# A decoder layer on eight cores: another order in the opening, small products dealt out, waits of two norms filled

## The chip, the cores and the metric

The kernel runs as one program on the 8 cores of one Trainium2 chip, each core on its own share of the tokens. No core waits for another. The metric is the device time of one execution in microseconds (us), that of the slowest core. The engines of a core are TensorE (PE), VectorE (DVE), ScalarE (ACT), GpSimd (POOL) and SyncE (SP), whose queue issues the DMAs.

## The reference

One layer of a hybrid decoder, with D_MODEL = 1024, D_FF = 2816, in float32:

```
x <- LN1(alpha*x + 0.5*SwiGLU_1(x))     SwiGLU(x) = (silu(x @ w_gate) * (x @ w_up)) @ w_down
x <- LN2(alpha*x + Mix(x))
x <- LN3(alpha*x + 0.5*SwiGLU_2(x))
```

Mix is one input projection whose columns feed two groups side by side, retention (8 heads, a decaying recurrent state per head, group norm, swish gate) and sliding-window attention (window 128, 8 query heads on 2 key heads); their outputs, 512 + 512 columns, go through one output projection. The inputs are a prompt of 1024 tokens and 8 sequences of 8 decode tokens with their states and caches. Outputs are the tokens, the new retention states and the new key and value caches.

## The kernel before

Each core computes FFN1 for 1024 token columns, then norm 1, the mixer, norm 2, FFN2 and norm 3 for what it owns, a prompt chunk of 128 tokens and 16 decode tokens (144 columns).

**FFN1** (lines 340 to 930) goes over 22 tiles of 128 hidden columns. Tokens and weights are split into a high part (fp32r, rounded by ACT) and a low part (the rest, by a subtraction), and each product is high by high, high by low and low by high. The low parts of tokens are made by DVE (`vector_lead` L232, `vector_second` L238 to L245, `vector_low` L257), those of weights by POOL (`split_tile` L633, `split_sums` L639). From tile 2 on, gate and up over both token halves C0 and C1 are made by seven products P1 to P7 of sums of blocks, in the order P1, P6, P7, P2, P5, P4, P3; the sums of a tile's weight blocks are DVE's (`sum_tile`, L862 to L867), those of token blocks are DVE's too (L239, L243, L248, L250, rounded by ACT at L228). P1 waits for POOL's first split of its tile, P6 for the second, which is that of a sum. The first two tiles are made by direct products instead: G0, U0, G1, U1 (gate and up, first and second half of the tokens), 24 matmuls of 128x512 each. `open_first` (L700 to L711) makes G0 and U0 of tile 0 as the first half comes in, in four parts of two k ("leads"); `direct` (L725, L728, L732) makes the others. `product` (L742 to L744) makes P1 to P7.

The order of each engine's work is that in which its block calls the steps (from L2399 on); nothing reorders it. SP issues all loads and stores from one queue. In FFN1 its step(f) waits until tile f - 1 is multiplied (`gu_done`, a count that the last matmul of each product raises), then loads tile f + 1's gate and up (`load_tile` L436, 0.5 MB each) into the buffers of tile f - 1, then waits for that tile's hidden values and stores them (`store_tile` L440), and loads or stores sums for the down products (L449).

**The mixer's end** (`tensor`, L1580 on): 8 products of the output projection (`multiply_out` L1536), the second product into the running state (`add_state` L1308), `retain` (L1504 scores by values, L1513 queries by the state), `turn_retention(1)` (decode tokens, L1525), 24 products of the output projection, `turn_retention(0)` (the prompt chunk), `end_products` (new states, L1322 and L1326, 24 products of 64x64). DVE makes the group norm from retain's result (L1863 to L1880) and the gate (`mx_mix`, L1848) from each turned part; `ret_gated[1]` and `ret_gated[0]` count them. `tensor_last` goes on with the output projection by column chunk, which needs both, and with norm 2's sums (L2095 to L2112).

**FFN2** (L2264 gate and up, L2272 down) goes over 22 tiles with weights from SP; its first tile takes the normed chunks `f_x` one by one from DVE (L2061) and ACT (L2071). Its `tensor` begins with a wait for ACT's copy of the prompt state (`kv_own_copied`). **Norm 3** sums by TensorE (L2014), squares on ACT (L2026), sums these (L2031).

The calls of the SP block in the opening, before:

```
ffn1.sync_early(sp, 0)
load.sync_lead(sp, 0)
ffn1.sync_early(sp, 1)
for n in range(1, LEADS):
    load.sync_lead(sp, n)
load.sync_second(sp)
ffn1.sync_second_tile(sp)
load.sync_small(sp)
ffn1.sync(sp)
```

Of the kernel before, what the change touches and what calls it, by code (L numbers as in the profile page):

```python
# [353 lines left out]
def ffn_stage(core, buffers, w_in, h_rows, h_sums_rows, d_sums_rows, rows_in, acc, wait_high, wait_x, lead_free, norm):  # L354
# [9 lines left out]
    gu_hi, gu_lo, sums_done = sem("gu_hi"), sem("gu_lo"), sem("sums_done")  # L364
    gu_done, silu_done = sem("gu_done"), sem("silu_done")
# [11 lines left out]
    DIRECT = {"G0": 1, "U0": 3, "G1": 4, "U1": 7}  # L377
    DIRECT_STEP = {"G0": 1, "U0": 2, "G1": 1, "U1": 3}
# [37 lines left out]
    def weights_of(f, j):  # L416
        return w_in[f, :, j, :]
# [13 lines left out]
    def sync_early(sp, j):  # L431
        sp.dma_start(flat(b_.gate0) if j == GATE else flat(b_.w_raw[0][UP]), weights_of(0, j)).then_inc(staged[0][j], 16)
# [134 lines left out]
    def scalar_early(act, j):  # L567
        round_tile(act, 0, 0, j, 0)

    def first_silu(act, f, c):  # L570
# [4 lines left out]
           .then_inc(silu_done, 1 if c else 2)  # L575
# [113 lines left out]
    def open_first(pe):  # L689
# [4 lines left out]
        for n in range(LEADS):  # L694
            ks = range(step * n, step * n + step)
            for j in (GATE, UP):
                pe.wait_ge(gu_hi, 2 * j + 2)
# [3 lines left out]
            pe.wait_ge(gu_lo, 2)  # L701
# [5 lines left out]
        mm.then_inc(gu_done, DIRECT_STEP["G0"])  # L707
# [332 lines left out]
class Mixer:  # L1040


    def __init__(self, core, i, o, at, x_split, small, eps, norm, ffn):
# [59 lines left out]
        for name, width in TABLE_PARTS:  # L1103
# [39 lines left out]
            "ret_turned1", "ret_turned0", "ends_done", "projected", "projected", "projected"))  # L1143
# [168 lines left out]
    def end_products(self, pe):  # L1312

        pe.wait_ge(self.k_seq_scaled, PASSES * SEQS)

        pe.wait_ge(self.gn[0], self.GN_STEPS)
        pe.wait_ge(self.ret_gated[1], 1)
        for h in range(2):
            d = slice(HD * h, HD * h + HD)
            for pair in range(PAIRS):  # L1320
                c = slice(HD * (2 * pair + h), HD * (2 * pair + h) + HD)
                pe.matmul(self.core.banks[0][d, HD * pair:HD * pair + HD], self.k_two[:, 0, c], self.v_two[:, 0, c],  # L1322
                          start=True, stop=True)
                for s in range(SEQS):
                    e = HD * (SEQS * pair + s)
                    mm = pe.matmul(self.core.banks[3][d, e:e + HD], self.k_seq[:, s, c], self.v_two[:, 1, c], start=True, stop=True)  # L1326
        mm.then_inc(self.tensor_steps.semaphore, 1)
# [166 lines left out]
    def retain(self, pe):  # L1494
# [1127 lines left out]
```

## Time and profile before

| what | us |
|---|---|
| three runs | 990.96, 992.66, 993.45 (median 992.66) |
| the profiled execution | 991.56 |
| its span on core 5, the core of the profile | 990.0 |
| spans of the eight cores | 986.7 to 990.0 |
| PE busy | 959.3 (97% of the span) |
| DVE, POOL, ACT busy | 491.1, 420.2, 286.1 |

The span of a core runs from its first instruction to its last; the time of the execution has some more around it, so the two stand side by side in the table. Busy times of engines overlap. The granted clock is the clock of TensorE in a stretch as a share of 2.4 GHz; at 0.50 it is at its lower level, 1.2 GHz. In rows of a timeline the first number is the start in us from the span's start, the second the duration, and what stands in square brackets the time for which the engine was idle just before and what ended it.

### The profile page before, as it was taken

The page shows a single profiled execution, that of the slowest core. Times are in us where ns is not written, and L with a number is a line of the kernel's source. Part 1 is how long each engine was busy: PE and PEld are TensorE (multiplying, and loading weights), DVE is VectorE, ACT ScalarE, POOL GpSimd, SP SyncE. Part 2 cuts the span into 40 slices and gives each one's busy share as a digit, 9 for nine tenths or more (in the row PEclk, how much of TensorE's full clock was granted, in tenths as well). Part 3 has the DMA queues.
Part 4 walks back from the last instruction along what each step waited for, and adds up shares of the span by engine and source line. Part 5 has one row for each costly group of instructions (what it writes and reads, how often), then busy time and mean ns, then how long its engine had stood idle before and what let it go on. Part 6 is the DMA issues. An engine that isn't in the chain of part 4 may idle for free.

```text
span 990.0 us, 13961 instructions; the slowest of 8 cores (986.7 to 990.0 us)
## 1 busy us (share of the span) xinstructions
PE 959.3 (97%) x5158; PEld 822.8 (83%) x5158; DVE 491.1 (50%) x560; ACT 286.1 (29%) x376; POOL 420.2 (42%) x189
## 2 busy tenths in 40 slices
PE   5999999999999999999999999999999999999996
PEld 4788888888888888887888888878898889999995
DVE  3975775765865756749294382476132214200003
ACT  4522323323233233234433353233133111100002
POOL 2486766766775775749475384200240000000000
PEclk9999999999999999999999999999999998899999
DMA  8343544535445445499975875003574029577700
GB/s 258 108 150 110 213 149 146 208 124 180 174 145 191 152 167 192 149 261 286 304 222 194 253 222 170 1 1 107 188 236 145 1 95 327 189 277 274 260 1 24
DMA packets 47912, 169.60 MB, mean 171 GB/s; under 512 B 4319, under 2 KB 4967, under 8 KB 41959
## 3 DMA queue, kind: packets, MB, share of 16 engines
q1 hardware_dynamic: 47847, 168.72, 51.2%
q8 instruction: 43, 0.70, 0.3%
q14 instruction: 22, 0.18, 0.1%
HBM read 134.82 MB, written 33.88 MB: 170 GB/s over the span
## 4 chain that ended last, share of the span: by engine, by line
PE 94%; DVE 2%; DMA 2%; issue 1%; ACT 1%; SPq 0%; POOL 0%; DVEq 0%; ACTq 0%; POOLq 0%
PE bank L744 13%; PE bank L743 13%; PE bank L742 13%; PE bank L2264 9%; PE bank L821 6%; PE bank L822 6%; PE bank L823 6%; PE bank L2272 4%; PE bank L1360 3%; PE bank L1287 3%; PE bank L1289 3%; PE bank L1288 3%; PE bank L1536 2%; DMA x_raw<-x_in 2%; PE bank L732 1%
## 5 line engine op out<-in xcount | busy, mean ns | idle before, releaser
L633 POOL TENSOR_TENSOR f_w_low<-f_w_raw,f_w_hi 128x1024 fp32r<-128x1024 f32 x43 | 113.4, 2638 | 132.1 <-DVE f_s_raw L867 111.9
L683 POOL TENSOR_TENSOR f_right_low<-f_right_raw,f_right_hi 128x1024 fp32r<-128x1024 f32 x35 | 101.9, 2926 | 63.2 <-ACT f_right_hi L537 63.2
L821 PE MATMUL bank<-f_right_hi,f_left_hi 128*128 128x512 f32 x280 | 109.0, 389 | 0.8 <-POOL f_right_low L683 0.8
L823 PE MATMUL bank<-f_right_low,f_left_hi 128*128 128x512 f32 x280 | 108.9, 389 | 0.0
L822 PE MATMUL bank<-f_right_hi,f_left_low 128*128 128x512 f32 x280 | 108.9, 389 | 0.0
L639 POOL TENSOR_TENSOR f_s_low<-f_s_raw,f_s_hi 128x1024 fp32r<-128x1024 f32 x40 | 106.0, 2650 | 0.0
L2264 PE MATMUL bank<-f_x,f_w 128*128 128x144 f32 x704 | 92.6, 292 | 3.2 <-DVE f_x L2061 3.2
L2264 PEld LDWEIGHTS bank<-f_x,f_w 128*128 128x128 f32 x704 | 90.6, 195 | 3.4 <-issue 3.4
L683 DVE TENSOR_TENSOR f_left_low<-f_left_raw,f_left_hi 128x1024 fp32r<-128x1024 f32 x35 | 74.2, 2151 | 28.2 <-ACT f_left_hi L537 28.2
L2325 DVE TENSOR_TENSOR f_h<-bank,f_silu 128x144 f32<-128x144 f32 x22 | 6.8, 308 | 118.9 <-PE bank L2264 114.9
L821 PEld LDWEIGHTS bank<-f_right_hi,f_left_hi 128*128 128x128 f32 x280 | 52.6, 188 | 12.1 <-issue 1.2
L742 PE MATMUL bank<-x_split,f_w_hi 128*128 128x512 f32 x160 | 62.2, 389 | 0.0
L743 PE MATMUL bank<-x_split,f_w_hi 128*128 128x512 f32 x160 | 62.2, 389 | 0.0
L744 PE MATMUL bank<-x_split,f_w_low 128*128 128x512 f32 x160 | 62.2, 389 | 0.0
L742 PE MATMUL bank<-f_extra_hi,f_s_hi 128*128 128x512 f32 x160 | 62.2, 389 | 0.0
L743 PE MATMUL bank<-f_extra_low,f_s_hi 128*128 128x512 f32 x160 | 62.2, 389 | 0.0
L744 PE MATMUL bank<-f_extra_hi,f_s_low 128*128 128x512 f32 x160 | 62.2, 389 | 0.0
L742 PE MATMUL bank<-x_split,f_s_hi 128*128 128x512 f32 x160 | 62.2, 389 | 0.0
L743 PE MATMUL bank<-x_split,f_s_hi 128*128 128x512 f32 x160 | 62.2, 389 | 0.0
L744 PE MATMUL bank<-x_split,f_s_low 128*128 128x512 f32 x160 | 62.2, 389 | 0.0
L823 PEld LDWEIGHTS bank<-f_right_low,f_left_hi 128*128 128x128 f32 x280 | 52.6, 188 | 11.0
L822 PEld LDWEIGHTS bank<-f_right_hi,f_left_low 128*128 128x128 f32 x280 | 52.6, 188 | 10.7
(308 smaller groups left out, 1904.6 us busy)
## 6 DMA issues: line engine op xcount, KB each, us to landing
f_w<-ffn_in SPq DMA_DIRECT2D x22, 1536.0 KB, 7.9
f_w_raw<-ffn_in SPq DMA_DIRECT2D x43, 512.0 KB, 4.6
h_rows<-f_h_full SPq DMA_DIRECT2D x22, 512.0 KB, 3.4
f_d_sums<-ffn_in SPq DMA_DIRECT2D x10, 1024.0 KB, 7.4
d_sums_rows<-f_d_sums SPq DMA_DIRECT2D x10, 1024.0 KB, 4.1
h_sums_rows<-f_h_sums SPq DMA_DIRECT2D x10, 1024.0 KB, 6.4
f_left_raw<-h_sums_rows SPq DMA_DIRECT2D x20, 512.0 KB, 4.8
f_right_raw<-d_sums_rows SPq DMA_DIRECT2D x20, 512.0 KB, 6.7
```

The lines of the kernel that those rows point to most:

```text
L633: pool.tensor_tensor(flat(b_.w_lo[s][j]), flat(raw), flat(b_.w_hi[s][j]).bitcast(F32), SUB)\
L639: pool.tensor_tensor(b_.s_lo[s][:, x, :, :], b_.s_raw[s][:, x, :, :], b_.s_hi[s][:, x, :, :].bitcast(F32), SUB)\
L683: engine.tensor_tensor(b_.lo[slot][j][:, :, :], b_.raw[slot][j][:, :, :], b_.hi[slot][j][:, :, :].bitcast(F32), SUB)\
L742: pe.matmul(out, hi[k], x_hi[k], start=first and k == 0, stop=False, skip_group_check=not first)
L743: pe.matmul(out, hi[k], x_lo[k], start=False, stop=False, skip_group_check=not first)
L744: mm = pe.matmul(out, lo[k], x_hi[k], start=False, stop=k == last, skip_group_check=not first)
L821: pe.matmul(out, h_hi[:, g, m], w_h[:, g, :], start=first and g == 0, stop=False, skip_group_check=name in MORE)
L822: pe.matmul(out, h_lo[:, g, m], w_h[:, g, :], start=False, stop=False, skip_group_check=name in MORE)
L823: mm = pe.matmul(out, h_hi[:, g, m], w_l[:, g, :], start=False, stop=last and g == 1, skip_group_check=name in MORE)
L1287: pe.matmul(out, self.xh[:, k, x], self.kv_hi[:, k, :], start=k == 0, stop=False)
L2264: mm = pe.matmul(self.sums(f, j), self.raw[s][:, j, k, :], self.x[:, k, :], start=k == 0, stop=k == KT - 1)
L2272: mm = pe.matmul(feature_chunk(self.core, c), self.raw[f % SLOTS][:, DOWN, c, :], self.h[f % 2][:, :], start=first, stop=first or f == FT ...
```

## The change

Four things are changed.

1. **Opening.** SP issues lead n and then part n of tile 0's gate and up weights (128x256 each, 0.125 MB) for n = 0 to 3, then tile 1's weights, then the second half of the tokens. ACT rounds and POOL splits tile 0's weights in these eight parts. TensorE makes G0 and U0 of tile 0, G0 and U0 of tile 1, then G1 and U1 of tile 0, G1 and U1 of tile 1. The counts of `gu_done` follow this order. DVE and ACT get an order to match: among others, the hidden values of the first half of tile 1 are multiplied before the token sums, and those of the second half of tile 0 before tile 2's weight sums.
2. **Mixer's end.** The 24 products of the output projection are dealt out between the parts of `retain` and the end products, which are split into `end_own` (now in bank 5) and `end_decode`; `turn_retention(0)` comes last. The wait for `kv_own_copied` moves from FFN2's `tensor` to `tensor_last`.
3. **Norm 2's wait.** `work_on` gives TensorE 12 products of constants (float32, 128x128x128, into bank 1) ahead of FFN2's first product.
4. **Norm 3's wait.** 6 such products ahead of the sums of squares.

```diff
     def vector_second(dve):
         b12, b22 = x_raw[:, LOW_K, C1], x_raw[:, HIGH_K, C1]
+        dve.wait_ge(second_loaded[0], 16)
+        dve.tensor_tensor(ex_raw[0][:, :, :], b12, lead[:, LOW_K, :], ALU.subtract).then_inc(summed, 1)
         dve.wait_ge(hi_done, LEADS + 1)
         dve.tensor_tensor(buffers.b12_lo[:, :, :], b12, buffers.b12_hi[:, :, :].bitcast(F32), ALU.subtract).then_inc(lo_done, 1)
-        dve.tensor_tensor(ex_raw[0][:, :, :], b12, lead[:, LOW_K, :], ALU.subtract).then_inc(summed, 1)
...
-    DIRECT = {"G0": 1, "U0": 3, "G1": 4, "U1": 7}
-    DIRECT_STEP = {"G0": 1, "U0": 2, "G1": 1, "U1": 3}
+    DIRECT = ({"G0": 1, "U0": 2, "G1": 5, "U1": 7}, {"G0": 3, "U0": 4, "G1": 10, "U1": 14})
+    DIRECT_STEP = ({"G0": 1, "U0": 1, "G1": 1, "U1": 2}, {"G0": 1, "U0": 1, "G1": 3, "U1": 4})
...
-    def sync_early(sp, j):
-        sp.dma_start(flat(b_.gate0) if j == GATE else flat(b_.w_raw[0][UP]), weights_of(0, j)).then_inc(staged[0][j], 16)
+    def sync_early(sp, n):
+        for j in (GATE, UP):
+            part = weights_of(0, j).rearrange("p (k n) -> p k n", k=KT)[:, lead_k(n), :]
+            sp.dma_start(first_raw(j)[:, lead_k(n), :], part).then_inc(first_in[n][j], 16)
...
-        sp.wait_ge(h_done, HALVES * f + HALVES)
+        sp.wait_ge(h_done, FIRST_H[f] if f < DIRECT_TILES else HALVES * f + HALVES)
...
     def gpsimd_early(pool):
-        split_tile(pool, 0, 0, GATE)
-        split_tile(pool, 0, 0, UP)
+        for n in range(LEADS):
+            for j in (GATE, UP):
+                high, low, count = early_part(n, j)
+                pool.wait_ge(high, count)
+                pool.tensor_tensor(b_.w_lo[0][j][:, lead_k(n), :], first_raw(j)[:, lead_k(n), :],
+                                   b_.w_hi[0][j][:, lead_k(n), :].bitcast(F32), SUB).then_inc(low, 4 if low is gu_lo else 1)
...
         open_first(pe)
-        for name in ("G1", "U1"):
-            direct(pe, 0, name)
-        for name in DIRECT:
-            direct(pe, 1, name)
+        for f, names in ((1, ("G0", "U0")), (0, ("G1", "U1")), (1, ("G1", "U1"))):
+            for name in names:
+                direct(pe, f, name)
...
-        for c in range(KT):
-            self.multiply_out(pe, PAIRS, c)
+        chunks = [(k, c) for k in range(PAIRS, KT) for c in range(KT)]
+
+        def project(count):
+            for _ in range(count):
+                self.multiply_out(pe, *chunks.pop(0))
+
+        project(KT)
         self.add_state(pe, 1, TILES - 1)
-        self.retain(pe)
+        project(3)
+        self.retain(pe, project)
+        project(1)
         self.turn_retention(pe, 1)
-        for k in range(PAIRS + 1, KT):
-            for c in range(KT):
-                self.multiply_out(pe, k, c)
+        pe.wait_ge(self.k_seq_scaled, PASSES * SEQS)
+        for h in range(2):
+            for pair in range(0, PAIRS, 2):
+                self.end_own(pe, h, (pair, pair + 1))
+                project(1)
+        pe.wait_ge(self.ret_gated[1], 1)
+        for h in range(2):
+            for pair in range(PAIRS):
+                self.end_decode(pe, h, (pair,))
+                if chunks:
+                    project(1)
+        project(len(chunks))
         self.turn_retention(pe, 0)
-        self.end_products(pe)
...
+    def work_on(self, pe, times):
+
+        for _ in range(times):
+            pe.matmul(self.core.banks[1][:, 0:P], self.minus_mean, self.minus_share, start=True, stop=True)
+
...
     def tensor(self, pe):
-        pe.wait_ge(*self.mix.scalar_steps.done("kv_own_copied"))
+        self.work_on(pe, 12)
...
         self.norm3.sum(pe, n)
+        self.work_on(pe, 6)
...
         def _(sp):
-            ffn1.sync_early(sp, 0)
-            load.sync_lead(sp, 0)
-            ffn1.sync_early(sp, 1)
-            for n in range(1, LEADS):
+            for n in range(LEADS):
                 load.sync_lead(sp, n)
+                ffn1.sync_early(sp, n)
+            ffn1.sync_second_tile(sp)
             load.sync_second(sp)
-            ffn1.sync_second_tile(sp)
             load.sync_small(sp)
             ffn1.sync(sp)
...
             for n in range(LEADS):
                 load.vector_lead(dve, n)
+            ffn1.first_multiply(dve, 0, 0)
             load.vector_second(dve)
-            ffn1.first_multiply(dve, 0, 0)
+            ffn1.first_multiply(dve, 1, 0)
             load.vector_sums(dve)
-            ffn1.first_multiply(dve, 0, 1)
             load.vector_low(dve, 2)
             load.vector_low(dve, 1)
+            ffn1.first_multiply(dve, 0, 1)
             ffn1.first_sums(dve)
-            ffn1.first_multiply(dve, 1, 0)
             load.vector_low(dve, 0)
             load.vector_low(dve, 3)
             ffn1.first_multiply(dve, 1, 1)
```

VectorE around tile 2's weight sums (`f_s_raw`). Before, with the multiplication of hidden values (L874) between the sums and the two low parts of token sums (`f_extra_low`):

```order
L874 TENSOR_TENSOR f_h_full<-bank,f_h_full 128x512
L257 TENSOR_TENSOR f_extra_low<-f_extra_raw,f_extra_hi_54 128x2048
L257 TENSOR_TENSOR x_split<-x_raw,x_split 128x4x512
L862 TENSOR_TENSOR f_s_raw<-f_w_raw 128x512
L863 TENSOR_TENSOR f_s_raw<-f_w_raw 128x512
L865 TENSOR_TENSOR f_s_raw<-f_s_raw,f_w_raw 128x512
L867 TENSOR_TENSOR f_s_raw<-f_w_raw,f_s_raw 128x512
L874 TENSOR_TENSOR f_h_full<-bank,f_h_full 128x512
L257 TENSOR_TENSOR f_extra_low<-f_extra_raw,f_extra_hi_53 128x2048
L257 TENSOR_TENSOR f_extra_low<-f_extra_raw,f_extra_hi_55 128x2048
```

The same place with the change (the lines are those of the changed file: L904 is the multiplication, L892 to L897 the sums, L258 the low parts):

```order
L258 TENSOR_TENSOR f_extra_low<-f_extra_raw,f_extra_hi_54 128x2048
L258 TENSOR_TENSOR x_split<-x_raw,x_split 128x4x512
L904 TENSOR_TENSOR f_h_full<-bank,f_h_full 128x512
L892 TENSOR_TENSOR f_s_raw<-f_w_raw 128x512
L893 TENSOR_TENSOR f_s_raw<-f_w_raw 128x512
L895 TENSOR_TENSOR f_s_raw<-f_s_raw,f_w_raw 128x512
L897 TENSOR_TENSOR f_s_raw<-f_w_raw,f_s_raw 128x512
L258 TENSOR_TENSOR f_extra_low<-f_extra_raw,f_extra_hi_53 128x2048
L258 TENSOR_TENSOR f_extra_low<-f_extra_raw,f_extra_hi_55 128x2048
L904 TENSOR_TENSOR f_h_full<-bank,f_h_full 128x512
```

The low parts of the extra sums, low(0) and low(3), now follow the weight sums directly.

TensorE at the mixer's end, from the second `add_state` on, before:

```order
L1308 MATMUL bank<-mx_kv_turn 64x64 x4
L1504 MATMUL bank<-mx_v_two,mx_p_ret 128x64 x8
L1513 MATMUL bank<-mx_state_start,mx_tables 128x64 x8
L1525 MATMUL bank<-small,mx_sq_dec 128x16 x4
L1536 MATMUL bank<-mx_mix,mx_wo_149 128x144 x8
L1536 MATMUL bank<-mx_mix,mx_wo_150 128x144 x8
L1536 MATMUL bank<-mx_mix,mx_wo_151 128x144 x8
L1525 MATMUL bank<-small,mx_o_tok 128x128 x4
```

With the change the same stretch begins like this (L1338 is `add_state`, L1571 the output projection, L1538 and L1548 `retain`, L1560 a turn, L1347 `end_own`):

```order
L1338 MATMUL bank<-mx_kv_turn 64x64 x4
L1571 MATMUL bank<-mx_mix,mx_wo_149 128x144 x3
L1538 MATMUL bank<-mx_v_two,mx_p_ret 128x64 x4
L1571 MATMUL bank<-mx_mix,mx_wo_149 128x144 x2
L1538 MATMUL bank<-mx_v_two,mx_p_ret 128x64 x4
L1571 MATMUL bank<-mx_mix,mx_wo_149 128x144 x2
L1548 MATMUL bank<-mx_state_start,mx_tables 128x64 x4
L1571 MATMUL bank<-mx_mix,mx_wo_149 128x144
L1571 MATMUL bank<-mx_mix,mx_wo_150 128x144
L1548 MATMUL bank<-mx_state_start,mx_tables 128x64 x4
L1571 MATMUL bank<-mx_mix,mx_wo_150 128x144
L1560 MATMUL bank<-small,mx_sq_dec 128x16 x4
```

And it ends like this (L1359 is `end_decode`, the second L1560 is `turn_retention(0)`):

```order
L1571 MATMUL bank<-mx_mix,mx_wo_151 128x144
L1359 MATMUL bank<-mx_v_two,mx_k_seq 64x64 x2
L1571 MATMUL bank<-mx_mix,mx_wo_151 128x144 x3
L1560 MATMUL bank<-small,mx_o_tok 128x128 x4
L1571 MATMUL bank<-mx_mix,mx_wo_152 128x144
```

The output projection's products now stand between the small ones, and nothing but the next product that needs it stands behind the turn of the prompt chunk.

## Rows read from the trace of the kernel before

**Rows 1.** The page's chain that ended last: shares of the span by engine.

```profile
PE 94%; DVE 2%; DMA 2%; issue 1%; ACT 1%; SPq 0%; POOL 0%; DVEq 0%; ACTq 0%; POOLq 0%
```

**Rows 2.** Span and mean granted clock by core, two of the eight.

```profile
core 0: 989.1 us, clock 0.993
...
core 5: 990.0 us, clock 0.991
```

**Rows 3.** Timeline of core 5, opening; xN: several instructions in one row.

```profile
15.19 1.06 ACT L212 ACTIVATE x_split<-lead 128x1024 fp32r<-128x1024 f32 x1 [0.67 <-DMA lead<-x_in]
...
22.61 1.07 PE L725 MATMUL bank<-f_b_hi,f_w_hi 128*128 128x512 f32 x4
...
37.52 1.98 PE L725 MATMUL bank<-x_split,f_w_hi 128*128 128x512 f32 x8
...
37.76 0.80 SPq L436 DMA_DIRECT2D f_w_raw<-ffn_in  x2
...
42.96 1.98 PE L725 MATMUL bank<-x_split,f_w_hi 128*128 128x512 f32 x8
...
44.70 0.68 DVE L862 TENSOR_TENSOR f_s_raw<-f_w_raw 128x512 f32<-128x512 f32 x1
...
47.52 2.41 POOL L633 TENSOR_TENSOR f_w_low<-f_w_raw,f_w_hi 128x1024 fp32r<-128x1024 f32 x1 [7.10 <-DVE f_s_raw L867]
...
49.88 4.45 POOL L639 TENSOR_TENSOR f_s_low<-f_s_raw,f_s_hi 128x1024 fp32r<-128x1024 f32 x1
...
59.51 0.80 SPq L436 DMA_DIRECT2D f_w_raw<-ffn_in  x2
...
62.00 0.39 PE L742 MATMUL bank<-f_extra_hi,f_s_hi 128*128 128x512 f32 x1
...
65.56 1.06 ACT L541 ACTIVATE f_w_hi<-f_w_raw 128x1024 fp32r<-128x1024 f32 x1 [0.55 <-DMA f_w_raw<-ffn_in]
```

**Rows 4.** Windows of core 5: busy of each engine, PEclk, DMA share, GB/s.

```profile
7.00:15.00 8.00, 5.12 (x15) 3.73 (x16) 3.09 (x3) 4.24 (x4) 4.42 (x2) 1.00 0.99 301
...
16.00:23.00 7.00, 7.00 (x32) 5.79 (x31) 2.65 (x2) 2.66 (x3) 0.00 (x0) 1.00 1.02 326
```

**Rows 5.** Timeline of core 4, opening.

```profile
38.83 0.81 SPq L436 DMA_DIRECT2D f_w_raw<-ffn_in  x2
...
47.51 0.69 DVE L862 TENSOR_TENSOR f_s_raw<-f_w_raw 128x512 f32<-128x512 f32 x1 [3.27 <-DMA f_w_raw<-ffn_in]
```

**Rows 6.** Timeline of core 0: P6 of tile 2 begins.

```profile
63.65 0.39 PE L742 MATMUL bank<-f_extra_hi,f_s_hi 128*128 128x512 f32 x1
```

**Rows 7.** Timeline of core 0, the mixer's end.

```profile
813.91 0.46 PE L1308 MATMUL bank<-mx_kv_turn 128*64 128x64 f32 x8
...
818.66 0.69 DVE L1863 TENSOR_REDUCE mx_gn_st<-bank 128x8 f32<-128x512 f32 x1 [3.87 <-PE bank L1513]
...
821.64 0.21 DVE L1848 TENSOR_TENSOR mx_mix<-bank,mx_gate 128x64 f32<-128x64 f32 x1
...
825.66 0.69 DVE L1848 TENSOR_TENSOR mx_mix<-bank,mx_gate 128x512 f32<-128x512 f32 x1 [2.43 <-PE bank L1525]
...
828.11 1.12 PE L1536 MATMUL bank<-mx_mix,mx_wo 128*128 128x144 f32 x7
```

**Rows 8.** Window of core 5, the mixer's end; columns as in rows 4.

```profile
815.30:822.10 6.80, 6.80 (x31) 6.64 (x32) 3.78 (x7) 0.30 (x1) 0.00 (x0) 0.50 1.02 328
```

**Rows 9.** Timeline of core 0, FFN2's start.

```profile
842.54 10.81 PE L2264 MATMUL bank<-f_x,f_w 128*128 128x144 f32 x64 [3.17 <-DVE f_x L2061]
...
845.02 0.88 DVE L2061 TENSOR_SCALAR f_x<-f_z,small 128x144 f32<-128x144 f32 x3
...
853.19 2.12 PE L2272 MATMUL bank<-f_h,f_w 128*128 128x144 f32 x16
```

**Rows 10.** Window of core 0, FFN2's first products; columns as in rows 4.

```profile
842.00:849.30 7.30, 6.76 (x33) 6.79 (x34) 3.55 (x9) 1.82 (x5) 0.00 (x0) 0.58 1.00 342
```

**Rows 11.** Timeline of core 5, norm 3.

```profile
980.18 2.20 PE L2031 MATMUL bank<-f_squares,minus_mean 128*128 128x144 f32 x16 [1.58 <-ACT f_squares L2026]
```

More of the change, by code:

```diff
@@ L364, in ffn_stage @@
     gu_hi, gu_lo, sums_done = sem("gu_hi"), sem("gu_lo"), sem("sums_done")
+    first_hi, first_lo = sem("first_hi"), sem("first_lo")
+    first_in = [[sem(f"first_in{n}{j}") for j in range(2)] for n in range(LEADS)]
     gu_done, silu_done = sem("gu_done"), sem("silu_done")
@@ L565, in silu_second, with early_part, scalar_early @@
         act.activation(h_full[:, s, C1], b_.u2[:, :], ACT.Silu).then_inc(silu_done, 1)
-    def scalar_early(act, j):
-        round_tile(act, 0, 0, j, 0)
+    def early_part(n, j):
+        last = n == LEADS - 1 and j == UP
+        return (gu_hi, gu_lo, 4) if last else (first_hi, first_lo, 2 * n + j + 1)
+    def scalar_early(act, n):
+        for j in (GATE, UP):
+            act.wait_ge(first_in[n][j], 16)
+            high, _, count = early_part(n, j)
+            act.activation(b_.w_hi[0][j][:, lead_k(n), :], first_raw(j)[:, lead_k(n), :], ACT.Copy)\
+               .then_inc(high, 4 if high is gu_hi else 1)
     def first_silu(act, f, c):
@@ L696, in open_first @@
             for j in (GATE, UP):
-                pe.wait_ge(gu_hi, 2 * j + 2)
+                high, _, count = early_part(n, j)
+                pe.wait_ge(high, count)
                 for k in ks:
@@ L1310, in add_state, with end_own, end_decode @@
         mm.then_inc(self.state_added, 1)
[L1312 to L1327, printed above, removed]
+    def end_own(self, pe, h, pairs):
+        d = slice(HD * h, HD * h + HD)
+        for pair in pairs:
+            c = slice(HD * (2 * pair + h), HD * (2 * pair + h) + HD)
+            mm = pe.matmul(self.core.banks[5][d, HD * pair:HD * pair + HD], self.k_two[:, 0, c], self.v_two[:, 0, c],
+                           start=True, stop=True)
+        if h == 1 and pair == PAIRS - 1:
+            mm.then_inc(self.tensor_steps.semaphore, 1)
+    def end_decode(self, pe, h, pairs):
+        d = slice(HD * h, HD * h + HD)
+        for pair in pairs:
+            c = slice(HD * (2 * pair + h), HD * (2 * pair + h) + HD)
+            for s in range(SEQS):
+                e = HD * (SEQS * pair + s)
+                mm = pe.matmul(self.core.banks[3][d, e:e + HD], self.k_seq[:, s, c], self.v_two[:, 1, c], start=True, stop=True)
+        if h == 1 and pair == PAIRS - 1:
+            mm.then_inc(self.tensor_steps.semaphore, 1)
     def turn_keys(self, pe, ps, done):
@@ L1492, in turn_decode_attention, with retain @@
             .then_inc(self.tensor_steps.semaphore, 1)
-    def retain(self, pe):
+    def retain(self, pe, project):
         pe.wait_ge(self.masked, 2)
@@ L1673, in copy_own_state @@
     def copy_own_state(self, act):
-        act.wait_ge(*self.tensor_steps.done("ends_done"))
-        act.activation(self.kv_own[:, :, :].rearrange("p t e -> p (t e)"), self.core.banks[0][:, 0:PAIRS * HD], ACT.Copy)\
+        act.wait_ge(*self.tensor_steps.done("own_ended"))
+        act.activation(self.kv_own[:, :, :].rearrange("p t e -> p (t e)"), self.core.banks[5][:, 0:PAIRS * HD], ACT.Copy)\
             .then_inc(self.scalar_steps.semaphore, 1)
@@ L2230, in sync @@
             self.load(sp, f)
+        sp.wait_ge(*mix.tensor_steps.done("ends_done"))
         sp.wait_ge(mix.ret_gated[0], 1)
-        sp.wait_ge(*mix.tensor_steps.done("ends_done"))
         self.load(sp, SLOTS - 1)
@@ L2427, in _ @@
             load.scalar_first(act)
-            ffn1.scalar_early(act, 0)
-            load.scalar_lead(act, 0)
-            ffn1.scalar_early(act, 1)
-            for n in range(1, LEADS):
+            for n in range(LEADS):
                 load.scalar_lead(act, n)
+                ffn1.scalar_early(act, n)
+            ffn1.second_weights(act)
+            ffn1.first_silu(act, 0, 0)
             load.scalar_second(act, 0)
-            ffn1.first_silu(act, 0, 0)
             load.scalar_second(act, 1)
+            ffn1.first_silu(act, 1, 0)
             load.scalar_sum(act, 0)
             load.scalar_sum(act, 1)
-            ffn1.second_weights(act)
             ffn1.first_silu(act, 0, 1)
```

35 lines of the change are left out of this document (23 added, 12 removed).

## Prediction

> **What bounds the kernel now.** The chain that ended last is TensorE for 94% [rows 1], so I look for places where TensorE waits or runs at half clock. The spans by core come next: core 5, on which the profile stands, and core 0 are 0.9 us apart [rows 2], and the end is the slowest core's, so I add up both. The profiled execution took 991.56 us, 1.56 above core 5's span; that is 1.1 below the median, 992.66. By the timeline three stretches are touched.
>
> Opening, core 5 [rows 3]: a direct product (24 fp32r matmuls) takes 5.44 us (37.52 to 42.96, G0 and U0 of tile 1), open_first ends where G1 begins, at 22.61, and P6 of tile 2 begins at 62.00. P1 is four k of 0.68, 2.72 us, so it begins at 59.28. Of the 36.67 us between, six products are 32.6; 4.0 are waits for the second half of the tokens. From P6 on FFN1 is a row of products without waits, so I measure the opening by P6's start.
>
> Mixer's end: on core 0 the stretch from add_state to tensor_last's first product takes 14.20 us at full clock [rows 7]; core 5 spends 6.8 us of it at a granted clock of 0.50, 1.2 GHz [rows 8], so it loses 3.4.
>
> FFN2's start: TensorE is idle 3.17 us behind norm2, and then the first 64 matmul instructions take 10.65 us to the down products [rows 9], with the clock at 0.58 in the mean [rows 10]. The tail of norm3 has a wait of 1.58 us [rows 11].
>
> **The opening, part by part.** SP now brings 3 MB (four leads, eight 0.125 MB weight parts) where the last lead stood before: that one began its rounding at 15.19 [rows 3]. The weight parts have rows of 1 KB. No row has a price for such rows; the nearest are leads (2 KB rows) at 301 GB/s and x_raw (4 KB rows) at 326 [rows 4]. On 16 engines a 2 KB packet then takes 0.109 us and a 4 KB one 0.201: 0.017 of overhead, and the 768 packets that the weights now have more (1024 of 1 KB for 256 of 4 KB) cost 0.8 us. SP also issues twelve DMAs where six stood; I take 1.0 for both, bounds 0 and 2: the last part lands at 16.2. Behind it stand ACT's roundings of the fourth lead and two parts, DVE's and POOL's low parts; G0 ends at 19.3, and U0's last 16 matmuls (two thirds of 5.44) at 22.9. On the weights' rows the Trainium skill, "DMA: Bandwidth & Descriptors", section Specifications, speaks for the change: from 512 B a transfer runs at full rate. By that the last part would land at 15.2 and the 22.9 be 21.9.
>
> Then six products run without a wait: tile 1's G0 and U0 cover 10.9 us, in which the second half lands and is rounded. The four waits' us are gained: the direct products end at 55.5.
>
> But tile 2 does not move with them. SP loads it at tile 0's U1, which before had four products behind it (21.8 us) and now has two (10.9). The issue comes at 22.9 + 4 x 5.44 = 44.7, 6.9 later than at 37.76. From there, by rows 3: the load takes 6.05 (tile 3: 59.51 to the rounding of its second half at 65.56, released by the DMA); DVE's four sums to POOL's start 2.8 (44.70 to 47.52); so T = 53.5. P1 needs POOL's gate low part, P6 the first sum's. POOL's split takes 2.41 when DVE is quiet and 4.45 beside a DVE subtraction [rows 3]. In the new order DVE's low(0) and low(3) stand right behind the sums. DVE starts its next instruction as the last one ends, POOL began 0.1 after it; so DVE goes first and both of POOL's splits take 4.45: P1 at 58.0, P6 at 53.5 + 8.9 + 0.3 = 62.7. TensorE waits 2.5 us between 55.5 and P1. The 4.0 us gained go there: **+0.7** on core 5 (62.00), and on core 0 62.9 against 63.65 [rows 6], **-0.75**. Bounds for the load: 5 and 8.7 (core 4's 38.83 to 47.51, whose releaser is the DMA [rows 5]). P7 to P3 follow 2.72 apart, and POOL, 4.45 apart, stays ahead of P5 and P4.
>
> The rule that speaks against this: the Trainium skill, "SBUF — State Buffer", section SBUF: two separate sides, says that of a DVE instruction with two SBUF inputs and a GpSimd one, whoever starts first has the shared port pair for its whole length and the other is fully blocked. The 4.45 against 2.41 agrees; by the rule each blocked split pays one whole subtraction. A model of split bandwidth would give the same 8.9, but not the rival below.
>
> **Mixer's end.** The work is the same: 24 projections, retain, the end products, two turns. At full clock it is core 0's 14.20 less 0.4 of issue gaps. Two waits are uncovered. ret_gated[1] comes 3.2 us after DVE's first reduce (818.66 to 821.85 [rows 7]); between retain's end, 0.2 before that reduce, and the wait stand turn_retention(1) (0.4), five projections (two such instructions, 0.245, each) and eight end_own products (a third of the end products' 2.8), 2.55 us, so TensorE waits 0.8. ret_gated[0] follows turn_retention(0), which is now the last: 0.69 of DVE [rows 7] and 0.35 of hand-offs, 1.0; before, 2.8 us of end products covered it. Sum 15.7. Core 0: **+1.5**. Core 5: with projections dealt in between the small products I take it that no drop comes: 3.4 - 1.5 = **-1.9**. Unknown is what a mix does to the clock: bounds none and 6.8 us at half.
>
> **FFN2's start.** The 24 instructions of work_on, at some 0.11 us, are 2.6 us and lie in the wait of 3.17; no engine waits for bank 1. If they ran at half clock, 5.3 us, they would be 2.1 late. If they keep the clock at 2.4 GHz, 64 instructions at 0.1225 (sixteen of the same shape take 2.12 with the last one's tail [rows 9]) are 7.84, and f_x's last chunks (845.02 + 0.88, 3.4 after the first product [rows 9]) leave the last k's four products, 0.5, and the second tile's 3.9: 7.8 as well, to which I add 0.3 for hand-offs: 8.1. Core 0: **-2.5**; core 5 about the same. Ends: 0 and -2.8. The six before norm3's squares (1.3 us) lie in its wait of 1.58 [rows 11]: 0.
>
> **The sum.** Core 0: 989.1 - 0.75 + 1.5 - 2.5 = 987.35. Core 5: 990.0 + 0.7 - 1.9 - 2.5 = 986.3. Core 0 is the last; with 1.56 around it **988.9 us**, 2.7 below the profiled execution and 3.8, or 0.38%, below the median.
>
> **The rivals.**
> A (forecast), 0.47: as above. Loads a little longer or shorter give 987 to 991.
> B, the wait for tile 2 shrinks, 0.22: POOL takes the pair first, or the load comes nearer to 5 us, since the store and the down sums that followed it directly now come later. Then the first split is 2.41 and P6 comes 2.0 earlier: 986.9; both together reach 985. For it: SP's later traffic; against: 0.1 us between the two starts.
> C, slower, 0.13: tile 2's chain is late. With core 4's load of 8.7 (+2.65) and an open_first that ends at 23.9 (+1.0, the 1 KB rows at their upper bound), TensorE waits 5 us, and a P1 at half clock behind that (5.4 us where POOL's pace leaves 4.5) adds 0.9: P6 comes 4.55 later, 993.5. It decides from P6 past 66.7 on core 0, where 992.66 is reached; a half-clock P6 too would make it 996. For it: core 4's row [rows 5]; against: tile 3's 6.05.
> D, the small products drop the clock all the same, 0.18: the tail at 1.2 GHz for 6.8 us costs 3.4 less the 0.8 wait, 991.5; FFN2's first products at half clock behind work_on, 991.4; both, 994. That is the change not doing what its waits' filling is for. For it: in core 5's stretch at half clock TensorE was busy all through [rows 8], so a filled wait alone need not hold the clock.
>
> **How the numbers follow.** A measurement of this kernel tells 0.3%, 3 us, from no change: faster means under 989.7, slower above 995.6. A lies around 988.9, somewhat over half of it below 989.7 (0.27); with nearly all of B 0.48. The rest of A, most of D and half of C are within: 0.42. The rest, C with half clock and D with a slow opening, 0.10. The range reaches from B at 985.0 to C at 993.8; A alone would be 987 to 991.
>
> **What would show it.** Tile 2's load issue near 44.7 and P6 near 62.7 on core 5, a TensorE wait of 2 to 3 us ahead of P1 released by POOL, none between 23 and 55; POOL's splits of tile 2 at 4.45 beside DVE's two subtractions; a granted clock of 1.0 from the mixer's end through FFN2's first tile, with waits of 0.8 and 1.0 us released by DVE. Wrong would make it: a P6 under 61 or over 65, a clock of 0.5 in either stretch, or cores that differ by more than 2 us.

## The result, and the profile after

The change makes the kernel slower: 1002.58, 1003.30 and 1004.73 us against a median of 992.96 before, a ratio of 1.0109 with a 95% interval of 1.0091 to 1.0126. Forecast were 988.9 us and a range up to 993.8. Some executions were disturbed, with a lower clock on several cores; every time and row here is of undisturbed ones (one each for e5, e6 and e8, two each for f1 and f2), and as the group of e5 to e8 held none of the kernel before, its times are set beside the medians of the other groups, 991.6 to 993.0.

Spans and clocks by core, four of the eight, beside [rows 2]:

```profile
core 1: 1003.2 us, clock 0.985
core 2: 990.5 us, clock 0.998
...
core 4: 1002.1 us, clock 0.987
core 5: 995.9 us, clock 0.993
```

Two cores end 6 to 13 us behind the others and have a lower clock; core 2 is 1.0 us from where it was (989.5). So there are two questions: what every core pays, and what cores 1 and 4 pay besides.

The opening, core 1, beside [rows 3]:

```profile
15.37 1.47 POOL L673 TENSOR_TENSOR f_w_low<-f_gate,f_w_hi 128x256 fp32r<-128x256 f32 x1 [1.87 <-ACT f_w_hi L593]
...
17.16 0.40 ACT L593 ACTIVATE f_w_hi<-f_w_raw 128x256 fp32r<-128x256 f32 x1
...
24.02 1.98 PE L756 MATMUL bank<-x_split,f_w_hi 128*128 128x512 f32 x8
...
46.02 0.82 SPq L449 DMA_DIRECT2D f_w_raw<-ffn_in  x2
...
52.64 0.69 DVE L892 TENSOR_TENSOR f_s_raw<-f_w_raw 128x512 f32<-128x512 f32 x1 [4.37 <-DMA f_w_raw<-ffn_in]
...
55.25 6.63 DVE L258 TENSOR_TENSOR f_extra_low<-f_extra_raw,f_extra_hi 128x2048 fp32r<-128x2048 f32 x2
...
55.48 4.26 POOL L659 TENSOR_TENSOR f_w_low<-f_w_raw,f_w_hi 128x1024 fp32r<-128x1024 f32 x1 [30.73 <-DVE f_s_raw L897]
```

```profile
59.70 4.42 POOL L665 TENSOR_TENSOR f_s_low<-f_s_raw,f_s_hi 128x1024 fp32r<-128x1024 f32 x1
...
59.88 0.47 PE L773 MATMUL bank<-x_split,f_w_hi 128*128 128x512 f32 x1 [3.06 <-POOL f_w_low L659]
...
64.26 0.47 PE L773 MATMUL bank<-f_extra_hi,f_s_hi 128*128 128x512 f32 x1 [1.42 <-POOL f_s_low L665]
```

The fourth part of the up weights is rounded at 17.16. POOL's 128x256 splits take 0.73 alone and 1.47 beside DVE's lead subtractions, but they hold TensorE little: its waits in open_first are 2.02 us for ACT's roundings and 0.14 for POOL on this core (for POOL 0 to 1.0 on the eight). open_first ends at 24.02 (23.1 to 25.0 on the eight cores; before, 22.5 to 24.5). Six products then run without a gap; tile 2 is loaded at 46.02, with two products to go, and arrives 6.6 us later. DVE's two low parts start at 55.25, POOL at 55.48, and both POOL splits last 4.3 and 4.4: TensorE waits 3.06 us at P1 and 1.42 at P6, both released by POOL. P6 begins at 64.26; over the cores at 61.8 to 66.4, 64.0 in the mean, where before had 62.9. Behind it DVE is late as well: in tile 2's last product TensorE waits for one of its parts.

```profile
79.06 0.47 PE L773 MATMUL bank<-x_split,f_s_hi 128*128 128x512 f32 x1 [0.92 <-DVE f_part L928]
```

On four cores the wait at P1 is followed by a stretch at 1.2 GHz; core 5, a window as in [rows 4]:

```profile
61.00:66.40 5.40, 5.29 (x13) 4.17 (x14) 5.30 (x4) 0.00 (x0) 5.40 (x2) 0.50 0.60 237
```

From P6 to the mixer's second add_state the cores need 0.8 to 2.8 us more than before.

The mixer's end on core 2, at full clock all the way (L1338 add_state, L1359 end_decode, L1571 the projection, L1560 the turn that comes last), beside [rows 7]:

```profile
812.44 0.46 PE L1338 MATMUL bank<-mx_kv_turn 128*64 128x64 f32 x8
...
822.89 0.51 PE L1571 MATMUL bank<-mx_mix,mx_wo 128*128 128x144 f32 x2
...
823.34 0.45 PE L1359 MATMUL bank<-mx_v_two,mx_k_seq 128*64 128x64 f32 x4
...
823.71 0.51 PE L1571 MATMUL bank<-mx_mix,mx_wo 128*128 128x144 f32 x2
...
830.27 0.60 PE L1560 MATMUL bank<-small,mx_o_tok 128*128 128x128 f32 x4
...
832.06 4.16 PE L1571 MATMUL bank<-mx_mix,mx_wo 128*128 128x144 f32 x32 [1.19 <-DVE mx_mix L1899]
```

From add_state to tensor_last's first product it takes 19.62 us, and on the six cores at full clock 19.62 to 19.66. A round of four end_decode instructions and two projection instructions starts every 0.82 us (822.89 to 823.71); the same six instructions took some 0.48 before (48 instructions of the end products in 2.8, and 0.245 for one projection of two). At ret_gated[1] nobody waits; behind the last turn the wait is 1.19.

The same place on core 1:

```profile
815.27 0.46 PE L1338 MATMUL bank<-mx_kv_turn 128*64 128x64 f32 x8
...
828.66 0.69 PE L1359 MATMUL bank<-mx_v_two,mx_k_seq 128*64 128x64 f32 x4
...
829.28 0.85 PE L1571 MATMUL bank<-mx_mix,mx_wo 128*128 128x144 f32 x2
...
830.06 0.69 PE L1359 MATMUL bank<-mx_v_two,mx_k_seq 128*64 128x64 f32 x4
...
842.93 5.90 PE L1571 MATMUL bank<-mx_mix,mx_wo 128*128 128x144 f32 x32 [1.19 <-DVE mx_mix L1899]
```

```profile
822.50:846.00 23.50, 22.31 (x98) 17.40 (x98) 6.07 (x16) 0.68 (x2) 0.00 (x0) 0.50 1.00 326
```

The round now takes 1.40 us, the stretch 27.66 (27.65 on core 4). The clock fell at 822.5 and stood at 0.50 for 23.5 us, with TensorE busy for 22.3 of them. Before, such a core had 6.8 us of it [rows 8] and 17.4 in all.

FFN2's start on core 2 (L2302 is work_on), beside [rows 9]:

```profile
843.14 2.84 PE L2302 MATMUL bank<-minus_share,minus_mean 128*128 128x128 f32 x24
...
846.47 0.73 PE L2320 MATMUL bank<-f_x,f_w 128*128 128x144 f32 x4 [0.49 <-DVE f_x L2112]
...
854.92 2.12 PE L2328 MATMUL bank<-f_h,f_w 128*128 128x144 f32 x16
```

work_on takes 2.84 us, the wait left ahead of the first product is 0.49, and the down products follow 8.45 us after it, on all eight cores (9.3 to 10.8 before). Ahead of norm 3's squares 0.25 of the 1.58 us of waiting is left, and the squares start when they did: nothing gained there.

On core 1 the account is: P6 0.8 later, 1.4 more up to add_state, the stretch 10.25 longer (17.41 before), 1.7 more of half clock in tensor_last, 0.9 less at FFN2's start: 13.3, for spans of 990.0 and 1003.2.

### The profile page after: what moved, and what is told of

Same layout as the page of the kernel before. It is cut to its first block, busy times and chain, and to the rows that moved or that the text cites. A ratio compares the mean times of both kernels' runs of the same rounds, so it can differ in the third digit from the quotient of the medians.

```text
span 1003.2 us, 14063 instructions; the slowest of 8 cores (990.5 to 1003.2 us)
## 1 busy us (share of the span) xinstructions
PE 974.2 (97%) x5194; PEld 830.6 (83%) x5194; DVE 495.9 (49%) x560; ACT 285.7 (28%) x382; POOL 421.5 (42%) x195
## 4 chain that ended last, share of the span: by engine, by line
PE 91%; DVE 3%; issue 2%; DMA 2%; POOL 0%; ACT 0%; SPq 0%; DVEq 0%; ACTq 0%; POOLq 0%
PE bank L773 12%; PE bank L774 12%; PE bank L775 12%; PE bank L2320 9%; PE bank L851 6%; PE bank L853 6%; PE bank L852 6%; PE bank L2328 4%; PE bank L1394 3%; PE bank L1317 3%; PE bank L1319 3%; PE bank L1318 3%; PE bank L1571 3%; DMA f_w_raw<-ffn_in 2%; PE bank L763 1%
## 5 line engine op out<-in xcount | busy, mean ns | idle before, releaser
L659 POOL TENSOR_TENSOR f_w_low<-f_w_raw,f_w_hi 128x1024 fp32r<-128x1024 f32 x42 | 107.3, 2555 | 130.5 <-DVE f_s_raw L897 130.4
L713 POOL TENSOR_TENSOR f_right_low<-f_right_raw,f_right_hi 128x1024 fp32r<-128x1024 f32 x35 | 102.4, 2939 | 62.7 <-ACT f_right_hi L550 62.6
L2320 PE MATMUL bank<-f_x,f_w 128*128 128x144 f32 x704 | 90.0, 286 | 0.7 <-DVE f_x L2112 0.5
L2320 PEld LDWEIGHTS bank<-f_x,f_w 128*128 128x128 f32 x704 | 87.8, 190 | 1.1 <-issue 1.1
L713 DVE TENSOR_TENSOR f_left_low<-f_left_raw,f_left_hi 128x1024 fp32r<-128x1024 f32 x35 | 76.6, 2223 | 22.3 <-ACT f_left_hi L550 22.3
```

The costliest lines, as they stand in the source:

```text
L659: pool.tensor_tensor(flat(b_.w_lo[s][j]), flat(raw), flat(b_.w_hi[s][j]).bitcast(F32), SUB)\
L713: engine.tensor_tensor(b_.lo[slot][j][:, :, :], b_.raw[slot][j][:, :, :], b_.hi[slot][j][:, :, :].bitcast(F32), SUB)\
L2320: mm = pe.matmul(self.sums(f, j), self.raw[s][:, j, k, :], self.x[:, k, :], start=k == 0, stop=k == KT - 1)
```

## The experiments

**Each part alone.** Theory S was that the fine dealing costs at every switch between a projection and a small product, and that a drop of the clock lasts as long as the mix. Rival O was that the opening is behind it all, through later transfers or a lower clock further on.

e1 takes the change and puts the mixer's end back:

```diff
-        project(3)
-        self.retain(pe, project)
...
+        self.retain(pe)
+        self.turn_retention(pe, 1)
+        for k in range(PAIRS + 1, KT):
+            for c in range(KT):
+                self.multiply_out(pe, k, c)
         self.turn_retention(pe, 0)
+        self.end_products(pe)
```

> The change with the mixer's end put back as before. Theory S (dealing the projections out costs time at each switch between large and small products, 19.6 us from add_state to tensor_last's first product where before took 14.2 at full clock; a clock drop in it then lasts as long as the mix): the stretch is back at 14.2 us at full clock or 17.4 with a drop, and the time is 990 to 994.5, no more than 0.2% from before, since the opening costs 1 to 3 us and norm 2's wait gives 1 to 2.4 back. Rival O (the opening is what costs, through later transfers or a lower clock later on): 1000 or more still.

Measured: 993.91, ratio 1.0022 (1.0011 to 1.0033). The stretch is back at 14.19 us on the two cores at full clock and 15.9 to 17.4 on the six with a drop. That rules rival O out.

e2 is the kernel before with the new mixer's end alone (the hunks of Mixer's methods as in the change, nothing else).

> The kernel before with only the mixer's end dealt out. Theory S: 19.6 us for the stretch on cores at full clock and some 27.7 on a core whose clock drops; the slowest core then has 996 to 1004 us. The prediction's pricing (15.7 us, waits of 0.8 and 1.0 and no price for a switch): 991 to 993, about as before. Rival O: as before.

Measured: 1002.09, ratio 1.0083 (1.0048 to 1.0117). In the profiled execution five cores have 19.62 to 19.63 us, three have 27.4 to 27.5. One of those, core 7 (L1308 is add_state, L1541 the projection):

```profile
813.83 0.46 PE L1308 MATMUL bank<-mx_kv_turn 128*64 128x64 f32 x8
...
841.33 4.87 PE L1541 MATMUL bank<-mx_mix,mx_wo 128*128 128x144 f32 x22 [1.19 <-DVE mx_mix L1869]
```

The dealing alone makes both the 19.6 and the 27.5. The seven runs tell the two apart: five lie at 1001.92 to 1004.92, and in each of them at least one core has a mean clock of 0.982 to 0.984; in the other two, 993.91 and 994.76, no core is under 0.994. So the price of the rounds alone is about 2 us against the 992.28 of the kernel before, and a long drop on a core adds some 8.

e3 is the kernel before with work_on at both places.

```diff
         pe.wait_ge(*self.mix.scalar_steps.done("kv_own_copied"))
+        self.work_on(pe, 12)
...
         self.norm3.sum(pe, n)
+        self.work_on(pe, 6)
```

> The kernel before with only the filled waits of norm 2 and norm 3. FFN2's first two tiles take 8.4 us instead of 9.3 to 10.8 on every core, and the time is 0.9 to 2.4 us shorter, 990.5 to 992 (0.998 to 0.999). If the filling only moves the drop of the clock to a later stretch: the 8.4 is there, but the time is as before, 993.

Measured: 990.44, ratio 0.9984 (0.9974 to 0.9995); FFN2's start takes 8.44 to 8.45 us on all cores. In the profile of the kernel before each of the eight cores has a stretch at 1.2 GHz there, in that of e3 none. Core 0, a window as in [rows 10]:

```profile
839.10:846.40 7.30, 6.57 (x51) 6.34 (x51) 3.86 (x10) 2.10 (x5) 0.00 (x0) 1.00 1.01 351
```

e4 is the kernel before with the new opening alone.

> The kernel before with only the new opening. From the trace of the change: P6 of tile 2 begins at 61.8 to 66.4 instead of 62.0 to 63.7, 1 us later in the mean and up to 4 on one core, and 1 to 1.8 us more are lost up to the mixer. Theory S: 994 to 997, 0.1 to 0.4% slower. The prediction's sum for this part: 0 to -0.75, 992 to 993.

Measured: 994.77, ratio 1.0029 (1.0017 to 1.0041); P6 at 61.5 to 66.3.

**What a switch costs.** e5 takes e2 and makes the groups of the end products twice as large:

```diff
-            for pair in range(0, PAIRS, 2):
-                self.end_own(pe, h, (pair, pair + 1))
-                project(1)
+            self.end_own(pe, h, range(PAIRS))
+            project(2)
...
-            for pair in range(PAIRS):
-                self.end_decode(pe, h, (pair,))
-                if chunks:
-                    project(1)
+            for pair in range(0, PAIRS, 2):
+                self.end_decode(pe, h, (pair, pair + 1))
+                project(2)
```

> The kernel before with the mixer's end dealt out as in the change, but the end products in 6 groups of twice the size (4 own + 2 projections, twice; 8 decode + 2 projections, four times) instead of 12. Theory S (each change from a projection to a small product costs some 0.2 us): 6 switches fewer, 1.2 us less: 18.4 us from add_state to tensor_last's first product at full clock instead of 19.6. If the time lies in something else that the change brought there (the bank of end_own, the turn that comes last, a slower product), the 19.6 stays. A core whose clock drops still has 25 us or more.

Measured: 17.70 to 17.73 us on seven cores, none of these with a drop, and 994.74. Core 6 had a drop, with 19.07 and not the 25 or more that I had expected. Core 1, with L1329 end_decode:

```profile
810.98 0.46 PE L1308 MATMUL bank<-mx_kv_turn 128*64 128x64 f32 x8
...
821.92 0.76 PE L1541 MATMUL bank<-mx_mix,mx_wo 128*128 128x144 f32 x4
...
822.61 0.68 PE L1329 MATMUL bank<-mx_v_two,mx_k_seq 128*64 128x64 f32 x8
...
823.22 0.76 PE L1541 MATMUL bank<-mx_mix,mx_wo 128*128 128x144 f32 x4
...
828.68 3.55 PE L1541 MATMUL bank<-mx_mix,mx_wo 128*128 128x144 f32 x27 [1.19 <-DVE mx_mix L1867]
```

A round of twice the work takes 1.30 (821.92 to 823.22) and not 2 x 0.82: six rounds fewer saved 1.9 us, 0.32 each, more than the 0.2 that I had expected.

g1 deals eight projections out behind the eight products of retain's first part, whose tile is 128x128 like the projection's:

```diff
                           start=h == 0 and t == 0, stop=True, skip_group_check=h > 0 or t > 0)
+                self.multiply_out(pe, PAIRS + 1, PAIRS * h + t)
...
-        for k in range(PAIRS + 1, KT):
+        for k in range(PAIRS + 2, KT):
```

> The kernel before with 8 of the 24 projections dealt out one by one behind the 8 products of retain's first part, whose weight tile is 128x128 as the projection's is (those of the end products are 128x64). Theory T (the price of a switch belongs to products whose tile differs from the projection's: in the change's trace the groups behind retain's first part show hardly any): 8 switches cost under 0.8 us in all, 14.2 to 15.0 us at full clock. Theory S in its plain form (any switch costs some 0.3 us): 16.5 us or more. Whether a fine mix here holds the clock is open: 0.50 on some cores would say that only blocks do.

Measured: 14.79 us on the three cores at full clock, 990.92, ratio 0.9986 (0.9974 to 0.9998). Core 1 (L1504 retain's first part, L1537 the projection):

```profile
813.66 0.46 PE L1308 MATMUL bank<-mx_kv_turn 128*64 128x64 f32 x8
...
815.26 0.46 PE L1537 MATMUL bank<-mx_mix,mx_wo 128*128 128x144 f32 x2
...
815.56 0.33 PE L1504 MATMUL bank<-mx_v_two,mx_p_ret 128*128 128x64 f32 x2
...
815.73 0.46 PE L1537 MATMUL bank<-mx_mix,mx_wo 128*128 128x144 f32 x2
...
825.13 0.63 PE L1526 MATMUL bank<-small,mx_o_tok 128*128 128x128 f32 x4 [0.35 <-DVE mx_o_tok L1881]
...
828.45 3.82 PE L1537 MATMUL bank<-mx_mix,mx_wo 128*128 128x144 f32 x29
```

A round takes 0.47 us, no more than its four instructions do without the mixing (16 of L1504 and 48 of the projection gave 0.12 each before), and 0.35 of the 0.6 over 14.2 is a new wait of the last turn for DVE. So a switch as such costs nothing here; the price was seen in rounds with products of a 128x64 tile. That it is the tile, and not another trait of these products, was argued from these rows and not tried alone. By the Trainium skill, "TensorEngine Tiling (Array Packing)", section Key Properties, changing the tiling mode drains TensorE, while a change of tile alone does not. The two rows agree with it: a round between 128x128 and 128x64 goes over twice and pays 0.32, a round within 128x128 pays nothing. Five cores had a drop, and with it 15.9 us.

**Blocks.** e6 is the kernel before with three blocks of four projections between the small products:

```diff
         self.add_state(pe, 1, TILES - 1)
+        for c in range(4):
+            self.multiply_out(pe, PAIRS + 1, c)
         self.retain(pe)
-        self.turn_retention(pe, 1)
-        for k in range(PAIRS + 1, KT):
-            for c in range(KT):
-                self.multiply_out(pe, k, c)
+        for c in range(4):
+            self.multiply_out(pe, PAIRS + 2, c)
+        self.turn_retention(pe, 1)
...
+        for c in range(4, KT):
+            self.multiply_out(pe, PAIRS + 1, c)
         pe.wait_ge(self.state_copied, 2)
```

> The kernel before with its mixer's end in the old order, but 12 of the 24 projections put in three blocks of 4 (ahead of retain, between its two parts, behind it). Theory S: three switches more, so 14.8 us at full clock instead of 14.2. If large products between the small ones hold the clock at all, no core drops, and the slowest core gains up to 2.6 us; if not, some cores show 0.50 as before and have 18 us.

Measured: 14.79 to 14.80 us on all eight cores, none with a drop, and 990.84. Core 5 (L1538 the projection):

```profile
813.96 0.46 PE L1308 MATMUL bank<-mx_kv_turn 128*64 128x64 f32 x8
...
818.29 2.32 PE L1515 MATMUL bank<-mx_state_start,mx_tables 64*128 64x64 f32 x16
...
828.75 3.45 PE L1538 MATMUL bank<-mx_mix,mx_wo 128*128 128x144 f32 x26
```

**The opening.** e7 is e4 with only G0 of tile 1 ahead of tile 0's second half:

```diff
-        for f, names in ((1, ("G0", "U0")), (0, ("G1", "U1")), (1, ("G1", "U1"))):
+        for f, names in ((1, ("G0",)), (0, ("G1", "U1")), (1, ("U0", "G1", "U1"))):
...
-            ffn1.first_multiply(dve, 1, 0)
             load.vector_sums(dve)
...
             ffn1.first_sums(dve)
+            ffn1.first_multiply(dve, 1, 0)
             load.vector_low(dve, 0)
```

(the counts of gu_done and h_done follow).

> The new opening alone, but with only G0 of tile 1 drawn ahead of tile 0's G1 and U1 (then U0, G1, U1 of tile 1), and the multiplication of tile 1's first half back between tile 2's sums and the low parts. Theory L (the opening loses because tile 2 is loaded when only two products are left): the load is issued at 41 instead of 46, four products cover it, TensorE doesn't wait for POOL at P1, and P6 begins at 59.5 to 61.5, 2 to 4 us earlier than in e4_opening_alone and 1 to 3 earlier than before; 989.5 to 992. If instead the 1 KB parts and the later end of open_first are what cost, it stays at 994 to 995.

Measured: 990.94, 991.06 and 992.55. P6 at 58.1 to 60.2 on seven cores; on one, where the load was issued at 43.8, at 62.6. Core 4:

```profile
41.13 0.82 SPq L449 DMA_DIRECT2D f_w_raw<-ffn_in  x2
...
50.26 2.41 POOL L659 TENSOR_TENSOR f_w_low<-f_w_raw,f_w_hi 128x1024 fp32r<-128x1024 f32 x1 [25.11 <-DVE f_s_raw L897]
...
57.20 0.39 PE L773 MATMUL bank<-x_split,f_w_hi 128*128 128x512 f32 x1
...
59.92 0.39 PE L773 MATMUL bank<-f_extra_hi,f_s_hi 128*128 128x512 f32 x1
```

From 41.13 there are three products left (I had expected four), 16.3 us, and P1 begins at 57.20 without a wait. The 1 KB parts are the same as in e4, so they are not what cost there. e7 changes two things, the issue of tile 2 and the place of one multiplication, by which POOL starts its first split ahead of DVE's low parts and needs 2.41 for it. The issue is enough by itself on this core, by an estimate from the rows: with the change's 4.26 and 4.42 the splits would be done at 54.5 and 58.9, still ahead of P1 and P6.

e8 is e4 with one wait more on VectorE:

```diff
         sum_tile(dve, 2, 0, 1)
+        dve.wait_ge(gu_lo, 4 * DIRECT_TILES + 2)
```

> The new opening alone, with one wait more on VectorE: behind tile 2's sums it waits until POOL has made the first two splits of tile 2, and only then makes low(0) and low(3). Theory X (POOL is blocked by one whole subtraction per split, as the trace of the change shows with 4.26 and 4.42): the splits take 2.4 each, P1 comes 2 us and P6 4 us earlier after the sums, and the time is 2 to 4 us below e4_opening_alone: 991 to 993. If the splits are slow for another reason they stay at 4.4, and the time is that of e4_opening_alone or later, 995 or more, since low(0) and low(3) come later.

Measured: 998.26, slower than e4. Core 2:

```profile
53.14 2.41 POOL L659 TENSOR_TENSOR f_w_low<-f_w_raw,f_w_hi 128x1024 fp32r<-128x1024 f32 x1 [29.35 <-DVE f_s_raw L897]
...
55.50 2.40 POOL L665 TENSOR_TENSOR f_s_low<-f_s_raw,f_s_hi 128x1024 fp32r<-128x1024 f32 x1
...
58.08 8.72 DVE L258 TENSOR_TENSOR f_extra_low<-f_extra_raw,f_extra_hi 128x2048 fp32r<-128x2048 f32 x2 [5.08 <-POOL f_s_low L665]
...
75.29 0.77 PE L773 MATMUL bank<-f_extra_hi,f_w_hi 128*128 128x512 f32 x1 [5.67 <-DVE f_part L922]
```

The splits take 2.41 and 2.40, and P6 comes at 58.6 to 62.5, 3.5 us earlier than in e4 in the mean. But the two subtractions are now made beside POOL's later splits (8.72 for both), DVE reaches its parts late, and TensorE waits 5.67 us further on; from P6 to add_state 757 to 759 us go by, where e4 had 750 to 753. The splits were slow for the reason given, but the blocked time only changed its place, and the 991 to 993 that I had expected did not come.

**Put together.** f1 is e3 with the blocks of e6; f2 is that with the opening of e7.

> The kernel before with the filled waits and with the mixer's end in three blocks of four projections (as in e6_coarse). If the blocks hold the clock (no drop on any of the 8 cores in e6_coarse) and cost 0.6 us: the stretch takes 14.8 us on all cores, FFN2's start 8.4, no granted clock of 0.50 from 805 to 990, and the slowest core comes to 985 to 987 us of span, 986.5 to 988.5 in all, 0.4 to 0.6% faster than before. If e6_coarse was luck, some cores show 18 us there, and the time is that of e3_norms_alone, 990.5.

> The same, and the opening of e7_one_ahead with it. Its P6 came at 58.1 to 62.6 where before has 62.0 to 63.7: 2 to 3 us less than f1_coarse_norms on most cores, 983 to 987, 0.6 to 0.9% faster than before. If a core's load of tile 2 is late again (issue at 43.8 on one core of e7_one_ahead), the slowest core keeps nothing of it, and the time is that of f1_coarse_norms.

Measured: f1 989.19 and 989.64, f2 986.78 and 987.80, where the kernel before had 991.27 to 992.81; for f2 a ratio of 0.9954 (0.9925 to 0.9982). f1 came 0.7 and 1.1 us above what I expected, f2 at the upper end and 0.8 above it. In f1 the stretch takes 14.79 and FFN2's start 8.45 on every core, with the clock at 1.00 from one to the other, as on core 2:

```profile
805.00:860.00 55.00, 53.67 (x442) 50.62 (x441) 19.17 (x45) 8.14 (x20) 0.00 (x0) 1.00 0.78 266
```

f2 is the fastest version here, 0.46% under the kernel before by two runs against three.

## Why the prediction was wrong

1. **"The work is the same ... Sum 15.7"** is the step that failed first. I took the durations of the projections and of the small products from rows in which each kind ran among its own, and gave a change from one to the other no price. It has one of 0.32 us a round with the end products (e5), 3.9 for the twelve rounds. With the last wait of 1.2 and some 0.3 around retain's parts that makes 19.62 us at full clock out of 14.20. It is 3.9 above the sum, and by itself takes the gain away: 988.9 would be 992.8. The sum was loose besides: its terms, 13.8, 0.8 and 1.0, make 15.6, and the 0.4 taken off for issue gaps was not there to take, as TensorE is busy for 14.05 of core 0's 14.20. The rows of before already named the two tiles, 128*64 and 128*128, and I had not read them for it.
2. **"I take it that no drop comes"** failed on two cores of eight, three in e2. Rival D named the drop but priced it as the 6.8 us seen before. In the mix it lasted 23.5, and every switch stretched too; so the price was 8.0 us on the stretch and 1.7 behind it instead of 2.6. This is the larger part of the miss (e2: some 2 us without such a drop, some 10 with it), and the sign named for being wrong, cores more than 2 us apart, came with 12.7. The row on which I rested "for" D, a TensorE that was busy at half clock, had said what mattered: filled is not the same as fast.
3. **The waits of 0.8 and 1.0.** The first didn't appear, since the rounds ahead of it had become longer; the second measured 1.19 with its hand-offs.
4. **The opening**: the mechanism was right in its order (load at two products' distance, DVE first, both splits at some 4.4, waits at P1 and P6), and the sizes were not. The last weight part landed at 17.2 in the mean of the cores, 2.2 us after the last lead before, for which I had taken 1.0 with a bound of 2; open_first ended at 24.1 in the mean and not 22.9. The load took 5.1 to 7.5 for 6.05, and on four cores P1 ran at half clock, as in rival C. P6 came at 64.0 in the mean, 1.1 later than before, and on core 5 at 66.37 for 62.7. That the delay goes on past P6 (0.8 us and more) I had left out with the words "FFN1 is a row of products without waits". For -0.75 on core 0 it measured +1.4 at P6 and +2.8 behind it, 1.7 of these a drop of the clock in the mixer at 794 us that other kernels show on other cores.
5. **The port rule.** The Trainium skill, "SBUF — State Buffer", section SBUF: two separate sides, was borne out: 2.41 without a DVE subtraction, 4.26 to 4.42 with one first (e8 against the change). Rival B's way, POOL first and P6 2.0 us earlier, came about in e8 with P6 3.5 earlier, but not its time. By the Trainium skill, "DMA: Bandwidth & Descriptors", section Specifications, the 1 KB parts should have cost nothing. The last part landed those 2.2 us later; other transfers stand in that time too, so no run here shows the rows' length alone.
6. **FFN2's start** was right: 8.45 for 8.1, so -2.2 on core 0 and -2.4 on core 5 for -2.5, and 0.16% by itself (e3).

Not settled is why the clock falls in a fine mix and stays down there, on some cores and not on others. With blocks of four projections it did not fall on any core of e6 and f1; that is a finding of 16 cores in two executions, not a mechanism.

## What to carry to other kernels

A duration taken from a row of one kind of instruction holds among its own kind; before dealing two kinds of product out one by one, price a round that has both, or leave the blocks whole. When work is drawn ahead to cover a wait, look at what is queued to start when the displaced work ends: here the next tile's load moved 7 us back and took the gain with it. A wait that is filled at full clock (norm 2's) paid. Three blocks of four projections cost 0.6 us and met no drop; the 17 pieces of the change, most of them a single projection, cost 5.4 and drops besides.

## What the hardware showed that I had not expected

A round of four instructions on a 128x64 tile and two projection instructions took 0.82 us at full clock and 1.40 at half, where the same six in rows of their own take 0.48; a round with 128x128 tiles took 0.47, just its sum. In the fine mix a clock that had fallen to 1.2 GHz stayed there for 23.5 us with TensorE busy for 95% of the time. Twelve products of constants in a wait of 3.17 us stood ahead of a start of FFN2 at 2.4 GHz on every core in the profiles of the change, e1, e3 and f1; in the kernel before every core had a stretch at 1.2 GHz there.
